# A streaming-encoder block whose feature-major passes read tokens and weight columns in another order

### What does this kernel compute?

```python
h = rms_norm(x, ln_pre_mix)
proj = h @ w_in                                  # 2048 x 7680: [u | v | q | k | v | gate_a | gate_b]
...
y_a = gmlp_branch(u, v_sg, ...) @ w_a_out        # 1024 x 2048
y_b = swa_branch(q, k, v, rel_bias, sinks) @ w_b_out
mix = (gate_a * y_a + gate_b * y_b) @ w_o        # 2048 x 2048
x = x + rms_norm(mix, ln_post_mix)
h2 = rms_norm(x, ln_pre_ffn)
up = h2 @ w_up                                   # 2048 x 16384
conv = sum(upp[:, i:i + s] * conv_w[i] for i in range(3))
gate, val = conv[..., :D_FF], conv[..., D_FF:]
x = x + rms_norm((gelu(gate) * val) @ w_down, ln_post_ffn)   # 8192 x 2048
```

### What was edited?

In the passes of `by_hi` and `by_lo` the moving tokens, and the result's columns with them, are taken in an order that depends on the ring slot: slot 0 from the last column to the first; slot 1 in pieces of 32 columns, the last piece first; slots 2 and 3 forwards, but for the narrow passes of slot 3, which go backwards. For slots 2 and 3 VectorE writes the low parts so that the columns of the two 128-column blocks alternate (element 2q + c holds column q of block c), and the narrow pass loads its stationary block at a step of two elements. Halves that other functions use (`dealt=False`) are written as before.

```diff
+DEALT = (2, 3)
...
-            def split(m, h):
+            def split(m, h, dealt=True):
 
                 dve.wait_ge(hi_ready, 8 * m + (h + 1))
-                dve.tensor_tensor(w_lo[:, h % RING, :], raw[:, h // 2, h % 2 * HALF:(h % 2 + 1) * HALF],
-                                  w_hi[:, h % RING, :].bitcast(F32), ALU.subtract).then_inc(lo_ready, 1)
+                full, hi = raw[:, h // 2, h % 2 * HALF:(h % 2 + 1) * HALF], w_hi[:, h % RING, :].bitcast(F32)
+                lo = w_lo[:, h % RING, :]
+                if dealt and h % RING in DEALT:
+                    full, hi = (v.rearrange("p (i c q) -> p i c q", i=4, c=2) for v in (full, hi))
+                    lo = lo.rearrange("p (i q c) -> p i c q", i=4, c=2)
+                dve.tensor_tensor(lo, full, hi, ALU.subtract).then_inc(lo_ready, 1)
...
+            def backwards(v):
+                return v[:, ::-1]
+
+            def last_pieces_first(v):
+                return v.rearrange("p (b s) -> p b s", s=32)[:, ::-1, :]
+
+            def forwards(v):
+                return v
+
+            WIDE_ORDER = (backwards, last_pieces_first, forwards, forwards)
+            NARROW_ORDER = (backwards, last_pieces_first, forwards, backwards)
+
             def by_hi(h, at, k, c, bank, start, stop):
-                return pe.matmul(ps[:, bank + c, :], w_hi[:, h % RING, at:at + P],
-                                 actT[:, k, :, :].rearrange("p a s -> p (a s)"), start=start, stop=stop)
+                order = WIDE_ORDER[h % RING]
+                return pe.matmul(order(ps[:, bank + c, :]), w_hi[:, h % RING, at:at + P],
+                                 order(actT[:, k, :, :].rearrange("p a s -> p (a s)")), start=start, stop=stop)
 
             def by_lo(h, at, k, c, bank, start, stop):
-                return pe.matmul(ps[:, bank + c, 0:S], w_lo[:, h % RING, at:at + P], actT[:, k, 0, :],
-                                 start=start, stop=stop)
+                order = NARROW_ORDER[h % RING]
+                slot = w_lo[:, h % RING, :]
+                block = slot[:, at - c * P + c:at - c * P + GC:2] if h % RING in DEALT else slot[:, at:at + P]
+                return pe.matmul(order(ps[:, bank + c, 0:S]), block, order(actT[:, k, 0, :]), start=start, stop=stop)
```

More of the change, by code:

```diff
@@ L864, in split_xs @@
                 dve.tensor_tensor(xs[:, h % RING, 1, :], src, xs[:, h % RING, 0, :].bitcast(F32), ALU.subtract)
-                split(m, h)
+                split(m, h, dealt=False)
             def add_out(g, bank, dst):
@@ L932, in _ @@
                     split_x(0)
-                    split(0, 0)
+                    split(0, 0, dealt=False)
             split_x(1)
-            split(0, 1)
+            split(0, 1, dealt=False)
             for h in (2, 3):
                 split_x(h)
-                split(0, h)
+                split(0, h, dealt=False)
             for h, k in ((4, 4), (5, None), (6, 6), (7, None)):
@@ L947, in _ @@
                     split_x(k + 1)
-                split(1, h)
+                split(1, h, dealt=False)
                 if h == 4:
@@ L1333, in _ @@
             split_rows(1, KD + 2, 1)
-            split(m, 2)
-            split(m, 3)
+            split(m, 2, dealt=False)
+            split(m, 3, dealt=False)
             residual(2, 0)
@@ L1338, in _ @@
             split_rows(1, KD + 2, 2)
-            split(m, 4)
+            split(m, 4, dealt=False)
             residual(3, 0)
             residual(3, 1)
-            split(m, 5)
+            split(m, 5, dealt=False)
             split_rows(1, KD + 2, 3)
-            split(m, 6)
-            split(m, 7)
+            split(m, 6, dealt=False)
+            split(m, 7, dealt=False)
             for t in range(T):
```

### What did one profiled run look like?

One profiled execution on the slowest core, in us unless ns is written; L12 is line 12 of the kernel. 1 busy time (PEld: TensorE's weight loads), 2 busy tenths in 40 slices (PEclk: granted clock), 3 DMA queues, 4 the chain that ended last, 5 costly groups with the idle time before them and its releaser, 6 DMA issues.

```text
span 1593.0 us, 24342 instructions
## 1 busy us (share of the span) xinstructions
PE 1583.2 (99%) x8652; PEld 1371.8 (86%) x8652; DVE 1260.5 (79%) x1836; ACT 829.2 (52%) x1124; POOL 2.0 (0%) x12
## 2 busy tenths in 40 slices
PE   9999999999999999999999999999999999999998
PEld 7888888888888888888888888888888888888886
DVE  6556677677797787777787777777777899989999
ACT  7544544456565654444444444444444565766664
POOL 0000000000000000000000000000000000000000
PEclk9999999999999999999999999999999999999999
DMA  9895455556566465556555565655666555555552
GB/s 370 270 230 186 159 185 165 178 159 205 192 240 217 150 211 184 187 184 200 188 189 184 184 194 187 198 184 185 187 187 196 194 211 210 206 198 205 185 211 106
DMA packets 234946, 313.15 MB, mean 197 GB/s; under 512 B 5360, under 2 KB 209808, under 8 KB 234000
## 3 DMA queue, kind: packets, MB, share of 16 engines
q1 hardware_dynamic: 231056, 306.44, 58.0%
q10 hardware_dynamic: 3840, 6.05, 1.5%
HBM read 309.58 MB, written 2.88 MB: 196 GB/s over the span
## 4 chain that ended last, share of the span: by engine, by line
PE 95%; DVE 4%; issue 0%; DMA 0%; ACT 0%; SPq 0%; DVEq 0%
PE ps L1490 44%; PE ps L1494 23%; PE ps L1581 15%; PE ps L1774 6%; PE ps L1631 3%; PE ps L1594 1%; DVE actT L1185 1%; DVE w_lo L1185 1%; PE ps L1505 1%; PE ps L1510 0%; DVE arena L1173 0%; PE ps L1720 0%; PE ps L1701 0%; DMA raw<-in_w_in_dram 0%; PE ps L1713 0%
## 5 line engine op out<-in xcount | busy, mean ns | idle before, releaser
L1490 PE MATMUL ps<-actT,w_hi 128*128 128x512 f32 x3072 | 717.1, 390 | 0.0
L451 ACT ACTIVATE w_hi<-raw 128x1024 fp32r<-128x1024 f32 x420 | 434.3, 1058 | 513.7 <-PE ps L1490 261.0
L858 DVE TENSOR_TENSOR w_lo<-raw,w_hi 128x1024 fp32r<-128x1024 f32 x422 | 506.1, 1222 | 242.9 <-ACT w_hi L451 240.6
L1490 PEld LDWEIGHTS ps<-actT,w_hi 128*128 128x128 f32 x3072 | 569.9, 188 | 114.1 <-issue 0.2
L1494 PEld LDWEIGHTS ps<-actT,w_lo 128*128 128x128 f32 x3072 | 383.4, 191 | 10.0 <-issue 1.7
L1494 PE MATMUL ps<-actT,w_lo 128*128 128x256 f32 x3072 | 389.4, 283 | 0.0
L1581 PE MATMUL ps<-w_hi,xs 128*128 128x512 f32 x832 | 226.6, 389 | 0.0
L1581 PEld LDWEIGHTS ps<-w_hi,xs 128*128 128x128 f32 x832 | 156.1, 188 | 32.3
L1581 PE MATMUL ps<-w_lo,xs 128*128 128x512 f32 x416 | 128.1, 389 | 0.0
L1185 DVE TENSOR_TENSOR w_lo<-raw,w_hi 128x1024 fp32r<-128x1024 f32 x96 | 117.0, 1219 | 0.0
L1375 DVE SCALAR_TENSOR_TENSOR arena<-arena,convw 128x256 f32<-128x256 f32 x256 | 106.8, 480 | 0.0
(11 more groups left out here) (181 smaller groups left out, 932.7 us busy)
## 6 DMA issues: line engine op xcount, KB each, us to landing
raw<-in_w_up_dram SPq DMA_DIRECT2D x128, 1024.0 KB, 5.4
raw<-in_w_down_dram SPq DMA_DIRECT2D x64, 1024.0 KB, 5.3
raw<-in_w_in_dram SPq DMA_DIRECT2D x58, 1024.0 KB, 5.2
raw<-in_w_o_dram SPq DMA_DIRECT2D x16, 1024.0 KB, 5.3
raw<-in_w_a_out_dram SPq DMA_DIRECT2D x8, 1024.0 KB, 5.3
raw<-in_w_b_out_dram SPq DMA_DIRECT2D x8, 1024.0 KB, 5.2
arena<-in_x_dram SPq DMA_DIRECT2D x1, 2048.0 KB, 16.7
arena<-in_x_dram ACTq DMA_DIRECT2D x2, 1024.0 KB, 6.3
```

The lines of the kernel that those rows point to most:

```text
L451: act.activation(w_hi[:, h % RING, :], raw[:, h // 2, h % 2 * HALF:(h % 2 + 1) * HALF], ACT.Copy)\
L858: dve.tensor_tensor(w_lo[:, h % RING, :], raw[:, h // 2, h % 2 * HALF:(h % 2 + 1) * HALF], w_hi[:, h % RING, :].bitcast(F32), ALU.subtract ...
L1490: return pe.matmul(ps[:, bank + c, :], w_hi[:, h % RING, at:at + P], actT[:, k, :, :].rearrange("p a s -> p (a s)"), start=start, stop=stop)
```

### How long did it take before?

| | before |
|---|---|
| time, median of 3 runs | 1594.72 us (1594.56 to 1594.9) |
| profiled execution: its own time / its span | 1594.84 us / 1593.0 us |
| TensorE busy | 1583.2 us, 99% |
| VectorE busy | 1260.5 us, 79% |
| ScalarE busy | 829.2 us, 52% |
| DMA | 313 MB, mean 197 GB/s |
| granted TensorE clock | 0.999 of full speed |
| chain that ended last | TensorE 95%, VectorE 4% |

### Did it help?

New time over old: 1.0043, so close to no change.

| | before | after |
|---|---|---|
| time, median | 1594.83 us (6 runs, 1594.56 to 1595.04) | 1601.57 us (6 runs, 1601.17 to 1601.88) |
| ratio after / before | | 1.0043, 95% interval 1.0031 to 1.0054 |
| profiled execution: its own time / its span | 1594.84 / 1593.0 us | 1601.63 / 1599.8 us |
| TensorE busy | 1583.2 us | 1590.3 us |
| VectorE busy | 1260.5 us | 1260.5 us |

The kernel became 6.7 us slower, by 0.43%: small, but six runs on either side don't overlap.

What follows compares the result with a forecast made beforehand. The prediction took TensorE to bound the kernel where the change acts, with no gap between passes. No pass, column or byte is removed, so its terms sum to zero: no change, 1595 us, range 1590 to 1640 us.

Steps and rivals of the forecast that it cites:

- likeliest case: Whole kernel: no change, 1595 us; a time within 0.2% had a chance of 0.5.
- the slower side: Whole kernel: a time slower than before, chance 0.35; faster had 0.15.
- the term that came: Wide and narrow passes: reading moving columns or writing sums backwards below full rate, 1 ns for each of 3840 passes, 4 us.
- no gap: Up-projection loop: every piece in the chain of waits is TensorE's; 32 narrow passes take 3.83 us, 32 wide ones 7.28 us.
- the zero sum: Reordered passes, step-of-two weight loads and 192 subtractions: no pass, column or byte removed; zero if order and step cost nothing.
- room: VectorE's low parts for the ring's last two slots: the second has about 3 us of slack, mostly hiding even a doubled subtraction.

### Why was the prediction right in its range and wrong in its likeliest case?

The forecast was no change, 1595 us, in a range of 1590 to 1640 us; it came to 1601.57 us, inside the range and on the slower side, which had a chance of 0.35. That the range held owes something to luck: its upper end lies 45 us above the forecast, an estimate of the author's for which no run shows a term (the dearest order tried, all four slots backwards, cost 18.4 us), and the term that came had been put at 4 us.

**What bounds the kernel.** The prediction said that TensorE's passes set the time with no gap between them in the up-projection loop, so that whatever a pass gains or loses arrives in full. That held. In the page, the 3072 wide passes grew from 717.1 to 725.3 us of TensorE's busy time and the 3072 narrow ones fell from 389.4 to 387.8 us; 8.2 - 1.6 = 6.6 us of the 6.8 us by which the span grew.

**The step that failed** was the condition of the zero sum, "if order and step of two cost nothing". Order does cost, in the wide passes. A pass of 512 columns takes about 227 ns forwards and 233 ns backwards. In the changed kernel the eight wide passes of the first slot of the weights' ring (backwards) take 1.87 us and those of the second (pieces of 32, last first) 1.86 us, against 1.81 us before, while the two slots left forwards keep 1.81 us (1.82 where the run of wide passes begins, 1.84 before).

**The main cause** of the 6.7 us is that a wide pass of 512 columns takes 6 to 7 ns longer when its moving tokens are read backwards or its columns are taken in pieces of 32. It is shown by undoing and by doing alone. With the wide passes put back to forwards and everything else of the change kept, the kernel took 1593.7 us, no more than the 1594.9 us before. With the reordered wide passes alone it took 1604.7 us, 9.8 us more. With all four slots backwards it took 1613.2 us, 18.4 more, and every wide pass 233 ns. The backward cost lies in the read of the moving tokens: a slot that read backwards and wrote forwards took 1.87 us for eight passes, one that read forwards and wrote backwards came back to 227 ns a pass.

**What was named but priced too low.** The prediction did list reading or writing backwards at less than full rate, as a side case of 1 ns for each of 3840 passes, 4 us. The term was mis-sized in both factors: it is 6 to 7 ns, and only for the 1536 wide passes. By the rounded times of the two slots, 768 x 7.5 + 768 x 6 = 10.4 us; 9.8 us were measured with the wide order alone. The 2304 reordered narrow passes paid nothing; in the kernel with all of the change but the wide order they kept TensorE busy for 389.5 us against 389.4.

**The stationary blocks read at every second element** added no time. A load at a step of two was recorded at 197 ns where a contiguous one took 192. A run of 32 narrow passes, half of them with such blocks, took 3.84 us with the wide passes forwards and 3.82 us in the full change, against 3.83 us before: 5 ns more in the load's record, nothing in the passes' time.

**VectorE.** The prediction gave the alternating subtractions room, about 3 us of slack for the second; it is about 4, since that slot is reached one slot later than was counted. The subtractions took 1.23 us as before and needed none of it.

**What no term covered.** Nothing in the prediction's sum saves, but two small savings were measured. One is in the rest of the change without the wide order: the first eight wide passes behind narrow ones took 1.82 us instead of 1.84, and the wide passes together 715.9 us instead of 717.1. The other shows only when both parts of the change meet, since their effects don't add up: +9.8 us for the wide order alone and -1.2 us for the rest alone give +8.6, and together they measured +6.7. In the trace most of the missing 1.9 us is in the narrow passes, 387.8 us of TensorE's time in the full change against 389.3 to 389.5 us in either part: these narrow passes got shorter only next to the reordered wide ones. Why was not tried, and stays open, as does what lies behind the cost of the backward read itself.

No order that was tried took as much as 1 ns off a pass on average over the kernel: the narrow ones of the full change, 1.6 us less for 3072, got furthest.

### What carries over to other kernels?

When TensorE's passes are the bound, the access pattern of the moving operand belongs in the sum even if bytes, columns and instructions are the same: in passes longer than 320 columns keep the moving read forwards (backwards, 512 columns took 233 ns instead of 227, 384 took 178 instead of 173, and 320 nothing more), and contiguous pieces at 64 float32 or more on the read and the write side (1.81 us for eight passes with pieces of 64, 1.86 with pieces of 32). A stationary block at a step of two, and VectorE writing that way, added no time here (389.5 us of narrow passes against 389.4, and 1223 ns a subtraction against 1222), so data can be laid out for other needs on that side. A change that treats ring slots differently carries its own experiment: cut the chain of waits into one stretch per slot and compare, before any further run.

### What did the runs show of the hardware?

- Read forwards, a pass took 119.7 ns with 256 columns, 173 with 384 and 227.5 with 512: 107.8 ns for 256 columns more, about 0.42 ns a column.
- A backward read of the moving columns (float32r, granted clock 0.999) costs 6.7 ns at 512 columns (7.47 us for 32 passes, 233.4 ns each, against 226.7), 4 to 5 ns at 384 (178 against 173 ns), and nothing at 320 (146.7 ns, what the line between 256 and 512 columns gives for forwards) or at 256 (a run of 32 narrow passes, half of them backwards, took 3.84 against 3.83 us). Halves of 256 read backwards one after the other in one pass cost as much as 512 at once (1.87 us for eight passes). The first passes of a forward read behind backward ones cost some 0.02 us more, once (1.83 against 1.81 us for eight).
- Writing the sums backwards costs nothing (1.59 us for seven passes, 227 ns each, as forwards). Pieces of 32 columns cost about 5 ns a pass when only the write has them (1.85 against 1.81 us for eight passes) and no more than 6 ns when read and write have them; pieces of 64, 128 and 256, last first, are free (1.81 us for eight passes of 64; 1.84 with 128 at the head of a run, as before; 227 ns a pass with 256).
- Loading a stationary block of every second float32 is recorded at 197 ns against 192 for a contiguous one, and the passes' time does not show it (3.84 against 3.83 us for 32 narrow passes, half of them with such blocks). VectorE's subtraction of 128 x 1024 float32 takes 1.23 us whether it writes at a step of two or not (mean of all 422: 1223 ns against 1222).
